# An encoder layer in fp32: raw buffers released after four of seven products, a semaphore of its own for one store, and low parts of h on VectorE

## The edit

Three things. The load into a raw buffer that held a quad of seven products waits for a new semaphore `raw_free`, raised by the fourth product, in place of the end of the quad. The fourth block's store raises `fourth_stored`; the fourth slot of "gates" waits only for it, and the wait for the others stands before the first sigmoid that overwrites them. VectorE makes both parts of h for a pair in one instruction each of 512 columns; GpSimd makes none. GpSimd's loop over the parts is gone.

```diff
--- before.py
+++ after.py
@@ -422,9 +422,10 @@
                              "shift_rows_ready", "offsets_ps", "y_done", "stored"))
         q_loaded = [sem(f"q_loaded{n}") for n in range(RAWS)]
         (t_step, t_made, t_hi_ready, t_lo_ready, sum_step, sums_ready, q_hi_ready, q_lo_ready, quad_done, p1_out, u_done, c_done,
-         c_gated, gates_stored, sig_m_loaded, sig_d_loaded) = (
+         c_gated, gates_stored, fourth_stored, raw_free, sig_m_loaded, sig_d_loaded) = (
             sem(n) for n in ("t_step", "t_made", "t_hi_ready", "t_lo_ready", "sum_step", "sums_ready", "q_hi_ready", "q_lo_ready",
-                             "quad_done", "p1_out", "u_done", "c_done", "c_gated", "gates_stored", "sig_m_loaded", "sig_d_loaded"))
+                             "quad_done", "p1_out", "u_done", "c_done", "c_gated", "gates_stored", "fourth_stored", "raw_free",
+                             "sig_m_loaded", "sig_d_loaded"))
         emb_loaded, x_again, ln_g_loaded = ([sem(f"{name}{n}") for n in range(2)] for name in ("emb_loaded", "x_again", "ln_g_loaded"))
 
 
@@ -499,6 +500,8 @@
                         sp.wait_ge(rows_stored, 16)
                     elif g in (2, 3):
                         sp.wait_ge(slot_done, SEC["start"].per_slot - (2 if g == 2 else 0))
+                    elif g >= RAWS and is_seven(g - RAWS):
+                        sp.wait_ge(raw_free, sevens_before(g - RAWS) + 1)
                     elif g >= RAWS:
                         sp.wait_ge(quad_done, g - RAWS + 1)
                     rows = w_in[0][2 * q * P:(2 * q + 2) * P, PAIR_COL + p * 2 * CW:PAIR_COL + (p + 1) * 2 * CW]
@@ -594,7 +597,7 @@
                 three(p1, oper_hi[:, k1, tok(0)], oper_lo[:, k1, tok(0)], hi[:, 0, :], raw_lo[:, 0, :], first, last)
                 three(p3, oper_hi[:, k2, tok(1)], oper_lo[:, k2, tok(1)], hi[:, 1, :], raw_lo[:, 1, :], False, False)
                 three(p2, oper_hi[:, k2, tok(0)], oper_lo[:, k2, tok(0)], hi[:, 2, :], raw_lo[:, 2, :], False, False)
-                three(p4, t_hi[:, n, 3, :], t_lo[:, n, 3, :], hi[:, 3, :], raw_lo[:, 3, :], False, False)
+                three(p4, t_hi[:, n, 3, :], t_lo[:, n, 3, :], hi[:, 3, :], raw_lo[:, 3, :], False, False).then_inc(raw_free, 1)
                 pe.wait_ge(q_lo_ready, splits_before(g) + 2)
                 three(p5, t_hi[:, n, 0, :], t_lo[:, n, 0, :], hi[:, 4, :], sum_lo[:, 0, :], first, last)
                 three(p7, t_hi[:, n, 1, :], t_lo[:, n, 1, :], hi[:, 5, :], sum_lo[:, 1, :], first, last)
@@ -952,7 +955,8 @@
 
                 act.wait_ge(quad_done, p * QUADS + QUADS - 1)
                 if p:
-                    act.wait_ge(gates_stored, 48 * p)
+                    act.wait_ge(fourth_stored, 16 * p)
+                    act.wait_ge(gates_stored, 32 * p)
                 act.activation(c_sb[0], mixed_banks(p)[0], ACT.Copy).then_inc(p1_out, 1)
 
             def gate_pair(p):
@@ -1060,6 +1064,8 @@
                 elif c.side[:2] == "gm" and j == 0 and c.side != "gm3_kv":
                     wait_slot_done(act, s, i, n - 1)
                     k = int(c.side[2])
+                    if k == 0:
+                        act.wait_ge(gates_stored, 32 * PAIRS)
                     act.activation(gm_sb[:, :, k * CW:(k + 1) * CW], acc[(s.chunk0 + ci - 1) % 2][:, :, :],
                                    ACT.Sigmoid).then_inc(gate_sig, 1)
                 elif c.side in ("mla", "mla_kv", "mla_last"):
@@ -1131,7 +1137,7 @@
                     for c, ci, j, n in slots_of(s):
                         side(s, i, c, ci, j, n)
                         if s.name == "gates" and n + AHEAD == RING - 1:
-                            act.wait_ge(gates_stored, 48 * PAIRS)
+                            act.wait_ge(fourth_stored, 16 * PAIRS)
                         if chunk_ahead(si, n + AHEAD):
                             split_hi(s, i, chunk_ahead(si, n + AHEAD), n + AHEAD)
 
@@ -1180,9 +1186,11 @@
                 dve.tensor_copy(stat[:, 4:6], pair[:, :, 0])
 
             def hT_pair(b):
-                for k in (2 * b, 2 * b + 1):
-                    dve.wait_ge(hT_val, k + 1)
-                    dve.tensor_copy(oper_hi[:, k, :], h_val[:, k % 4, :]).then_inc(hT_hi, 1)
+                k, v = 2 * b, h_val[:, 2 * b % 4:2 * b % 4 + 2, :]
+                dve.wait_ge(hT_val, k + 2)
+                dve.tensor_copy(oper_hi[:, k:k + 2, :], v).then_inc(hT_hi, 2)
+                dve.wait_ge(hT_hi, k + 2)
+                dve.tensor_tensor(oper_lo[:, k:k + 2, :], v, oper_hi[:, k:k + 2, :].bitcast(F32), ALU.subtract).then_inc(hT_lo, 2)
 
             def evacuate(s, i, n, pieces):
 
@@ -1738,12 +1746,6 @@
                     pool.dma_start(dst, src).then_inc(bias_loaded[b], 16)
 
 
-            for k in range(KT):
-                pool.wait_ge(hT_hi, k + 1)
-                pool.tensor_tensor(oper_lo[:, k, :], h_val[:, k % 4, :], oper_hi[:, k, :].bitcast(F32),
-                                   ALU.subtract).then_inc(hT_lo, 1)
-            pool.wait_ge(hT_ps, KT // 2)
-
             pool.wait_ge(rows_ready, 1)
             pool.wait_ge(rows_ready2, 1)
             pool.wait_ge(bias_in, 64)
@@ -1754,7 +1756,7 @@
                 dst = gates_d[2 * p:2 * p + 2].rearrange("i p t n -> p i t n")
                 for n, (piece, c) in enumerate(((dst[:, 1, 1, :], c_sb[3]), (dst[:, 1, 0, :], c_sb[2]), (dst[:, 0, :, :], c_first[:, :, :]))):
                     pool.wait_ge(c_gated, 3 * p + n + 1)
-                    pool.dma_start(piece, c).then_inc(gates_stored, 16)
+                    pool.dma_start(piece, c).then_inc(gates_stored if n else fourth_stored, 16)
             pool.wait_ge(rows_stored, 16)
             shape = [P, TT, 2, ROPE]
             for n, (turns_, chunks0) in enumerate(((None, SEC["unit0"].chunk0 + 1), (6, SEC["mla"].chunk0 + 1), (None, SEC["mla7"].chunk0 + 1))):
@@ -1775,7 +1777,8 @@
 
 
             pool.wait_ge(mix_ready, GH // QUAD)
-            pool.wait_ge(gates_stored, 48 * PAIRS)
+            pool.wait_ge(fourth_stored, 16 * PAIRS)
+            pool.wait_ge(gates_stored, 32 * PAIRS)
             for n in range(PAIRS):
                 if n:
                     pool.wait_ge(merged, n)
```

## What the kernel has to compute

```python
h = layer_norm(x, emb_ln_g, emb_ln_b)
proj = h @ w_in                       # 4096 x IN_WIDTH: latents, q/k/v of branch B, silu gates, merge gates r
q_a, kv_a, dq, dk, dv, g_mla, g_dswa, r_mla, r_dswa = split(proj)
y_mla  = (mla_attention(q_a, kv_a, ...) * silu(g_mla))  @ w_o_mla
y_dswa = (dilated_mixture(dq, dk, dv, rel_bias) * silu(g_dswa)) @ w_o_dswa
merged = sigmoid(r_mla) * y_mla + sigmoid(r_dswa) * y_dswa
out = layer_norm(ALPHA * h + merged @ w_out, ln_g, ln_b)
```

## Where the time went without the edit

| | |
|---|---|
| median of 3 runs | 2756.9 us (2756.23 to 2757.88) |
| profiled execution | 2756.3 us, span 2754.5 us |
| TensorE matmul busy | 2716.7 us (99%), granted clock 0.996 |
| VectorE / ScalarE / GpSimd busy | 1729.4 / 1216.6 / 123.9 us |
| start section | first product at 21.70 us, a slot of the first chunk then every 3.2 us from 40 us on |
| start of one 128x512 matmul to the next | 0.23 us (timeline near 757 us) |
| quads | low parts of the 112 quads start from 166.7 to 747.3 us |
| store of the fourth / third / first blocks of the last pair, issued at | 761.33 / 762.12 / 763.55 us |
| first slot of "gates" / fourth slot, first matmul | 759.38 / 772.53 us |

### One profiled run, no edit

The page is one execution under the profiler, slowest core; times in us unless marked ns, Lnnn a source line. Parts: engine busy times, 40 slices in busy tenths (PEclk is TensorE's granted clock), DMA queues, the critical chain, the costliest instruction groups (busy, mean ns, idle before and its releaser), DMA issues.

```text
span 2754.5 us, 34908 instructions
## 1 busy us (share of the span) xinstructions
PE 2716.7 (99%) x12628; PEld 2262.7 (82%) x12628; DVE 1729.4 (63%) x1788; ACT 1216.6 (44%) x1329; POOL 123.9 (4%) x177
## 2 busy tenths in 40 slices
PE   7999999999999999999999999999999999999998
PEld 5988888888878899888888888888888888888886
DVE  8778888888854577545454554545465555656567
ACT  4445455454444455434343433434344333533333
POOL 4000000000000011000000000000000000000000
PEclk9999999999999999999999999999999999999998
DMA  6656566666666533666656666666666666577765
GB/s 201 194 196 225 199 214 214 214 214 211 201 191 192 167 126 126 191 193 168 198 174 199 185 192 181 186 177 196 178 193 212 220 221 206 190 234 229 226 216 180
DMA packets 248183, 539.33 MB, mean 196 GB/s; under 512 B 16201, under 2 KB 32949, under 8 KB 248036
## 3 DMA queue, kind: packets, MB, share of 16 engines
q1 hardware_dynamic: 238160, 506.52, 58.7%
q0 software_dynamic: 8656, 28.49, 3.9%
q10 hardware_dynamic: 1224, 2.44, 0.2%
HBM read 525.78 MB, written 11.61 MB: 195 GB/s over the span
## 4 chain that ended last, share of the span: by engine, by line
PE 94%; DVE 3%; DMA 2%; issue 0%; POOL 0%; ACT 0%; SPq 0%; DVEq 0%
PE acc L549 23%; PE acc L551 23%; PE acc L550 23%; PE bank L556 3%; PE bank L557 3%; PE bank L558 3%; PE acc L556 3%; PE acc L558 3%; PE acc L557 3%; DMA q_raw<-in_w_in 2%; DVE q_low L1237 1%; PE bank L729 1%; PE bank L779 1%; PE bank L763 1%; PE acc L662 0%; PE acc L654 0%
## 5 line engine op out<-in xcount | busy, mean ns | idle before, releaser
L1156 DVE TENSOR_TENSOR w_lo<-w_raw,w_hi 128x1024 fp32r<-128x1024 f32 (+3 forms) x768 | 900.1, 1182 | 758.6 <-ACT w_hi L905 746.3
L905 ACT ACTIVATE w_hi<-w_raw 128x1024 fp32r<-128x1024 f32 (+3 forms) x768 | 769.5, 1015 | 798.7 <-PE acc L551 756.5
L549 PE MATMUL acc<-w_hi,oper_hi 128*128 128x512 f32 (+1 forms) x2352 | 914.1, 389 | 4.8 <-DVE w_lo L1156 4.8
L551 PE MATMUL acc<-w_hi,oper_lo 128*128 128x512 f32 (+1 forms) x2352 | 905.1, 385 | 0.0
L550 PE MATMUL acc<-w_lo,oper_hi 128*128 128x512 f32 (+1 forms) x2352 | 904.3, 385 | 0.0
L549 PEld LDWEIGHTS acc<-w_hi,oper_hi 128*128 128x128 f32 x2352 | 442.2, 188 | 89.9 <-DVE w_lo L1156 5.2
L551 PEld LDWEIGHTS acc<-w_hi,oper_lo 128*128 128x128 f32 x2352 | 441.9, 188 | 88.1
L550 PEld LDWEIGHTS acc<-w_lo,oper_hi 128*128 128x128 f32 x2352 | 442.5, 188 | 84.3
L947 ACT ACTIVATE q_hi<-q_raw 128x2048 fp32r<-128x2048 f32 x112 | 214.1, 1913 | 269.3 <-DVE q_raw L1231 243.9
L1237 DVE TENSOR_TENSOR q_low<-q_raw,q_hi 128x2048 fp32r<-128x2048 f32 x112 | 252.3, 2283 | 11.3 <-ACT q_hi L947 11.3
L556 PE MATMUL bank<-q_hi,oper_hi 128*128 128x512 f32 x365 | 142.9, 392 | 3.0 <-DVE q_low L1237 3.0
(11 more groups left out here) (301 smaller groups left out, 2656.5 us busy)
## 6 DMA issues: line engine op xcount, KB each, us to landing
w_raw<-in_w_in SPq DMA_DIRECT2D x448, 512.0 KB, 3.8
q_raw<-in_w_in SPq DMA_DIRECT2D x112, 1024.0 KB, 4.9
w_raw<-in_w_out SPq DMA_DIRECT2D x128, 512.0 KB, 3.7
w_raw<-in_w_o_mla SPq DMA_DIRECT2D x64, 512.0 KB, 4.0
w_raw<-in_w_o_dswa SPq DMA_DIRECT2D x32, 512.0 KB, 3.9
w_raw<-in_w_q_b SPq DMA_DIRECT2D x32, 384.0 KB, 3.5
w_raw<-in_w_in SPq DMA_DIRECT2D x32, 288.0 KB, 3.3
w_raw<-in_w_kv_b SPq DMA_DIRECT2D x32, 256.0 KB, 2.8
```

Of the source, the lines that this page charges most:

```text
L549: pe.matmul(y, hi[:, k, tok(t)], wh, start=first, stop=False)
L551: ins = pe.matmul(y, lo[:, k, tok(t)], wh, start=False, stop=last)
L905: act.activation(w_hi[:, n % RING, 0:w], w_raw[:, n % RING, 0:w], ACT.Copy).then_inc(w_hi_ready, 1)
L1156: dve.tensor_tensor(w_lo[:, n % RING, 0:w], w_raw[:, n % RING, 0:w], w_hi[:, n % RING, 0:w].bitcast(F32), ALU.subtract).then_inc(w_lo_read ...
```

## Expected

The prediction took TensorE, busy 99% of the span at the full granted clock, to bound the kernel. Its sum was 2756.9 - 9 (quads) - 4.7 (handover) + 0.3 (start) = 2743.5 us, range 2739 to 2751.

## Timing with the edit

About level: a run takes 0.34% less time than it did.

The changed kernel takes 2748.85 us (median of 7, 2748.21 to 2749.5) against 2757.88 us before (median of 7 on the same chips, 2756.23 to 2761.64): ratio 0.9966, 95% interval 0.9956 to 0.9976, so 9.0 us or 0.34% faster. The forecast was 2743.5 us (range 2739 to 2751).

A forecast was written before the change was run, and what follows sets the result against it.

The forecast's parts named there:

- the quads: Loads into raw buffers: freeing after the fourth of seven products starts a load 2.1 us earlier, saving 9 of 12.3 us.
- the handover to the gates: Fourth weight slot of the gates waits for the fourth block's store instead of all three, saving about 4.7 us.
- the start: GpSimd's low parts of h go to VectorE, whose pairs delay TensorE at first; net about 0.3 us lost.
- The strongest way to slower: Start: VectorE's extra 0.69 us stays in most pairs (+10 us), earlier loads only collide; about 2762 us, chance of slower 0.03.

## Review

### Why the prediction was right in direction and in range, and 5 us too low

The measured 2748.85 us lay inside the range of 2739 to 2751 us. The forecast was a sum of three terms: 9 us saved in the quads, 4.7 us saved at the handover to the gates, 0.3 us lost in the start. One of them, the quads, missed by more than half; the two others were off by less than 1 us. Of the 5.3 us between forecast and result 1.0 us is the starting point: the sum began at 2756.9 us, the median of three runs, and seven runs gave 2757.88.

**The main cause of the gain is the handover to the gates.** There one weight slot waits for its memory, which holds one gate block on its way to storage; it used to wait for the stores of all blocks and now waits for that block's alone. With only the fourth block's semaphore taken back the kernel took 2754.33 us instead of 2748.85, so it is worth 5.5 us of the 9.0. The forecast was 4.7 us, counted as idle time. The mechanism was right and the size off: 1.8 us of waiting stayed (the fourth block's store took 4.80 us, and two slots still came late), and about 2 us came from the clock, which the forecast left out: with the shared semaphore put back the twelve matmuls behind the gap took 5.1 us instead of 2.7. In the kernel before, behind the 4.8 us gap, the granted clock was 0.56 of full between 772.5 and 777.4 us, mostly at 1.2 GHz; after the short stall of the changed kernel it was 1.00 between 765.8 and 770.7 us. The Trainium skill, "TensorE: Matmul & The Clock Gate", Part 1, says that the clock has two levels, 1.2 and 2.4 GHz, set by how busy the engine has lately been. The trace agrees: those matmuls start 0.43 us apart behind the gap and then 0.23.

**The step that failed is the quads: 9 us of 12.3 counted as saved.** The forecast compared averages (2.1 us of earlier load against stalls of 0.7 us on average). With the early release undone the kernel took 2752.71 us, so the release is worth 3.9 us at the median, and the trace shows 9.7 us of waits left of 12.3. In the kernel before, 6.0 us of the 12.3 stood at the six boundaries between column pairs, where TensorE comes to quad 3, and 6.3 us at eleven other places. The release took away all eleven, as forecast. The six it did not help; they grew to 9.7 us. Two things were overlooked.

1. The release is early only where the quad four places back has seven products. Quad 4 of each column pair follows quad 0, which is direct, so its load starts no earlier. VectorE makes quad 4's sums ahead of quad 3's low part, so that load holds quad 3. At the second boundary of the changed kernel: from the end of quad 0 TensorE has quads 1 and 2 to do, 45 matmuls of 0.227 us or 10.2 us; the load (6.46 us) and VectorE's four instructions (4.84 us) take 11.4 us with the gaps between them. The 1.2 us left is the stall, once per boundary. With quad 3's low part put first the kernel took 2741.29 us.
2. The load of quad 4 runs beside the three stores of the gate blocks (1 MB), and beside them it is long. In the changed kernel it took 6.49 us to its first use at the second boundary. With the stores held back until five quads later it took 4.90 us, TensorE waited for no low part in the quads, and the kernel took 2739.46 us instead of 2748.85. So the collision costs 9.4 us in the changed kernel. It was there before the change, and the change made it worse:

| boundary | 1 | 2 | 3 | 4 | 5 | 6 |
|---|---|---|---|---|---|---|
| load of quad 4, issue to landing, before | 4.8 | 6.9 | 5.7 | 5.7 | 5.9 | 5.4 |
| the same, after | 5.7 | 6.5 | 6.6 | 6.5 | 6.5 | 6.6 |
| first store issued behind the load by, before | 2.4 | 0.9 | 0.9 | 0.9 | 0.9 | 1.1 |
| the same, after (minus: ahead of it) | 0.7 | -0.7 | -0.7 | -0.7 | -0.7 | -0.1 |
| wait of TensorE's weight load, before | 0.4 | 2.1 | 0.9 | 0.9 | 1.1 | 0.6 |
| the same, after | 0.9 | 1.7 | 1.8 | 1.7 | 1.7 | 1.8 |

The stores go out earlier because VectorE gets to them earlier. At the second boundary quad 2's sums began at 335.21 us instead of 339.33, and so the last pass over the gate blocks at 340.00 us instead of 344.12. On average the load took 6.4 us instead of 5.7, and the six waits grew by 3.7 us. With the early release undone the stores stand 0.8 to 1.0 us behind the load at five boundaries again, and the load takes 5.8 us on average. That the order of the two is the reason, and not something else in the release, was not tried alone; why the load took 6.9 us at the second boundary in the kernel before is open. The Trainium skill, "DMA: Bandwidth & Descriptors", Queues, rings and completion order, says that each DMA engine takes turns between the queues that have work for it, a packet at a time. The longer load beside the stores, which run in another queue, agrees with that.

What was forecast for the quads could therefore be had, but not by the early release alone. With the stores also held back the quads lost nothing. With the stores held back and the early release undone the kernel took 2755.27 us, because the stores then met another load.

**The start: 0.3 us lost was forecast, 0.2 us gained was measured**, which is no difference. The forecast took the extra subtractions for the larger side; they were the smaller one. With the low parts on GpSimd the start section took 58.5 us, on VectorE 56.7: the extra subtractions (0.69 us each) are more than paid for. GpSimd's late low parts, which held TensorE 1.4 us, are gone, and VectorE's scalings fall from 9.5 to 7.0 us; how the gain divides between the two was not measured. Of this 1.8 us a gap of VectorE near the end took 1.2 us back; the rest is within the scatter of the executions.

The strongest way to slower had two halves: the extra VectorE work for h stays on the path, and the earlier loads only collide with other traffic, together 2762 us. The first did not happen. The second did in part, and it was priced at zero in the sum: at the six boundaries it hit the load that is not released earlier, and made it land later than before. That the total still fell inside the range rests on the handover's gain and on the width of the range, not on the term for the quads.

### What to carry to other kernels

Before a buffer is freed earlier, list each load with the event that releases it and what stands behind it in every engine's order: a rule that covers "most" of them leaves the stall at the exception, and averages of waits hide it. Then ask what other transfers run beside the load that is left, and whether they move with the change: here three stores beside one load per pair cost 9.4 us. TensorE's waiting at those places was 6.0 us before the change and 9.7 us after it. The 4.8 us gap on TensorE cost about 2 us more than its length, because the engine came back at the lower clock.

### What the runs showed of the hardware

- A short stall of TensorE costs more than the matmul's idle time. The matmul behind one starts at 354.23 us and the next at 354.56, 0.33 us apart instead of 0.23. Besides, the profile counts idle time from the end of the matmul before, which comes 0.39 us after its start and so 0.16 us later than the pace. In the changed kernel the six stalls are 7.2 us of idle matmul time (4.0 + 3.2) and 9.7 us by the weight loads; the quads took 584.3 us against 575.3 us without stalls, a loss of 9.0 us. In four more kernels the waits of the weight loads were 12.3, 4.2, 16.8 and 17.9 us and the losses 10.8, 3.4, 14.7 and 16.1 us. The weight load's wait, less about 0.1 us per stall, comes close to the loss.
- A 1 MB load takes 4.8 us from issue to landing when alone. Quad 4's takes 6.5 us beside 1 MB of stores, and quad 6's, which runs beside the rest of the stores and other loads, up to 8.4 us in the kernel with quad 3's low part first.
- VectorE's scalings of x took 9.5 us in all while GpSimd made low parts and 7.0 us while it did not. The Trainium skill, "SBUF — State Buffer", SBUF: two separate sides, says that VectorE and GpSimd share one pair of ports, and that whichever of them starts an instruction that needs the pair holds it for the whole instruction and blocks the other. The runs agree that VectorE is slowed; which instruction held it they do not show.
- The granted clock between 19.3 and 30 us was 0.84 in two of the eight profiles (the changed kernel and the one with the early release undone) and 1.00 in six. The start section took 56.7 us in these two and 56.3 us in the four others with the low parts on VectorE, so it goes with about 0.4 us.
- The gap on VectorE near the end, 1.2 to 1.4 us, comes in all six kernels where VectorE makes the low parts, and in neither of the two others, though the code there is the same. The profile names a matmul as its releaser, which had ended 0.34 us before. The cause was not tried and stays open.
